# A streaming-encoder layer: chunk scores alternated tile by tile, the fp32 norm moved to ScalarE, and the affine of the norm moved later on GpSimd

### What does this kernel compute?

```python
def hybrid_mixer(x, positions, w_in, lam_vecs, lambda_init, subln_g, rel_bias, w_o):
    h = x @ w_in                                   # q, k, v of both head groups
    ya = diff_attention(rope(qa), rope(ka), va)    # 4 heads, pairs of 64, values 128, chunk-causal
    yb = chunk_rel_attention(qb, kb, vb, rel_bias) # 8 heads of 64, own chunk and the 8 before
    return concatenate([ya, yb]) @ w_o

x = layer_norm(alpha * x + hybrid_mixer(x), ln1)                 # norm 0 below
x = layer_norm(alpha * x + memory_cross_attention(x, mem), ln2)  # norm 1 below
x = layer_norm(alpha * x + square(relu(x @ w_up)) @ w_down, ln3)
```

### What was edited?

1. `DIFF_UNITS`: within each group of differential attention the diagonal (masked) key block comes first, then blocks 0 to g-1.
2. `chunk_kts`: the key tiles of a chunk group are taken as 4G-4, 4G, 4G-3, 4G+1, 4G-2, 4G+2, 4G-1, 4G+3: a tile without bias and one with bias in turn (4G-1 has both bias and mask). In chunk attention the list runs `A m+2, V m, A m+3, V m+1`.
3. `ln` on DVE becomes one small product (minus mean times reciprocal deviation, four columns). A new unit `xn` lets ACT write the bf16 normalized tile straight from X; a new unit `xh` lets ACT write the fp32 normalized tile in place, and POOL's affine follows that.
4. The fills hold `xn` for norm 0, group 0, spread as fills, and no affine; all affines stand in `cross_order`. There each `xh` and `af` comes behind the units that wait for the bf16 tiles, and one or two more units (`up 0 0 1`) move forward.
5. `vo`: the first unit of a group waits for three heads, multiplies six of the eight key and head blocks, and waits for the fourth head only then.

```diff
-DIFF_UNITS = [("d", g, h, i) for p in range(4) for h in range(4) for g in DIFF_SEQ[2 * p:2 * p + 2] for i in range(g + 1)]
+DIFF_UNITS = [("d", g, h, i) for p in range(4) for h in range(4) for g in DIFF_SEQ[2 * p:2 * p + 2]
+              for i in [g] + list(range(g))]
 def chunk_kts(G):
-    return list(range(max(0, 4 * G - 4), 4 * G + 4))
+    if G == 0:
+        return [0, 3, 1, 2]
+    return [kt for n in range(4) for kt in (4 * G - 4 + n, 4 * G + n)]
...
         if G == 0:
-            c += wo + [(("ln", 0, 0), 0.0, 0)] + [(("af", 0, t), 0.0, 0) for t in range(4)]
+            c += wo + [(("ln", 0, 0), 0.0, 0)] + [(("xn", 0, t), 1.0, 0) for t in range(4)]
...
-        if m + 2 < len(ATT):
+        if N_DIFF <= m and m + 2 < len(ATT):
+            o.append(("A", m + 2))
+            values(m)
+            o.append(("A", m + 3))
+        elif m + 2 < len(ATT):
             o.extend([("A", m + 2), ("A", m + 3)])
-        if not first:
+        if not first and (m < N_DIFF or m + 2 >= len(ATT)):
             values(m)
         values(m + 1)
-    return o + [f[0] for f in fills[1]] + [("ln", 0, 1)] + [("af", 0, t) for t in range(4, 8)]
+    return o + [f[0] for f in fills[1]]
...
-    def normal(ln, G):
-        return [("ln", ln, G)] + [("af", ln, t) for t in range(4 * G, 4 * G + 4)]
+    def cast(ln, G):
+        return [("ln", ln, G)] + [("xn", ln, t) for t in range(4 * G, 4 * G + 4)]
+    def affine(ln, G):
+        return [(k, ln, t) for t in range(4 * G, 4 * G + 4) for k in ("xh", "af")]
...
-    o += scores(0, wo[8:9], wo[9:12]) + values_around(0, turn(0, 1))
-    o += scores(1, wo[12:13], normal(0, 2) + normal(1, 0) + wo[13:15]) + values_around(1, turn(0, 2)) + wo[15:16]
-    o += scores(2, turn(1, 0), normal(0, 3) + normal(1, 1)) + values_around(2, turn(0, 3))
-    o += scores(3, turn(1, 1) + ups[:1], normal(1, 2)) + values_around(3, turn(1, 2)) + normal(1, 3)
-    return o + ups[1:] + turn(1, 3)
+    o += affine(0, 0) + scores(0, wo[8:9], cast(0, 1) + wo[9:10] + affine(0, 1) + wo[10:12])
+    o += values_around(0, turn(0, 1))
+    o += scores(1, wo[12:13], cast(0, 2) + cast(1, 0) + wo[13:14] + affine(0, 2) + wo[14:15])
+    o += values_around(1, turn(0, 2)) + wo[15:16] + affine(1, 0)
+    o += scores(2, turn(1, 0), cast(0, 3) + cast(1, 1)) + values_around(2, turn(0, 3)) + affine(0, 3) + affine(1, 1)
+    o += scores(3, turn(1, 1) + ups[:2], cast(1, 2)) + values_around(3, turn(1, 2)) + cast(1, 3)
+    return o + ups[2:5] + affine(1, 2) + ups[5:] + turn(1, 3) + affine(1, 3)
...
-                        emptied(e, *[("z", G, h) for h in range(4)])
+                        emptied(e, *[("z", G, h) for h in range(3)])
...
-                    for half in range(2):
-                        j = chain(PS[b + half], [(PX[:, c, ts], VP[:, c, half * 512:(half + 1) * 512]) for c in range(8)])
+                    for cs in (range(6), range(6, 8)):
+                        if t % 4 == 0 and cs[0] == 6:
+                            emptied(e, ("z", G, 3))
+                        for half in range(2):
+                            for c in cs:
+                                j = e.matmul(PS[b + half], PX[:, c, ts], VP[:, c, half * 512:(half + 1) * 512],
+                                             start=c == 0, stop=c == 7)
...
-                    for i in range(4):
-                        e.wait_ge(s_xh[ln], 4 * G + i + 1)
-                        e.copy(xn[ln][i], X[4 * G + i]).then_inc(s_xn[ln], 1)
+                elif k == "xn":
+                    ln, t = it[1:]
+                    e.wait_ge(s_rstd[ln], t // 4 + 1)
+                    e.wait_ge(s_nmr[ln], t // 4 + 1)
+                    if t >= 4 and t % 4 == 0:
+                        ready(e, ("tr", ln, t // 4 - 1, 1))
+                    e.activation(xn[ln][t % 4], X[t], AF.Identity, scale=rstd[:, ln, t:t + 1],
+                                 bias=nmr[:, ln, t:t + 1]).then_inc(s_xn[ln], 1)
+                elif k == "xh":
+                    ln, t = it[1:]
+                    e.wait_ge(s_xn[ln], t + 1)
+                    e.activation(X[t], X[t], AF.Identity, scale=rstd[:, ln, t:t + 1],
+                                 bias=nmr[:, ln, t:t + 1]).then_inc(s_xh[ln], 1)
...
-                    for t in range(4 * G, 4 * G + 4):
-                        e.tensor_scalar(X[t], X[t], mv[:, ln, t, 0:1], rstd[:, ln, t:t + 1], ALU.subtract,
-                                        ALU.mult).then_inc(s_xh[ln], 1)
+                    e.scalar_tensor_tensor(nmr[:, ln, 4 * G:4 * G + 4], mv[:, ln, 4 * G:4 * G + 4, 0], -1.0,
+                                           rstd[:, ln, 4 * G:4 * G + 4], ALU.mult, ALU.mult).then_inc(s_nmr[ln], 1)
```

9 lines of the change are left out of this document (4 added, 5 removed).

### What does the profiler show before the change?

How to read it: one execution, slowest core, us unless ns; L and a number is a source line. 1 busy time by engine, 2 the same in 40 slices (tenths; PEclk the granted TensorE clock), 3 DMA queues, 4 the chain that set the end, 5 groups by cost and what they waited for, 6 DMA issues and landing times.

```text
span 1265.6 us, 19235 instructions; the slowest of 8 cores (1261.0 to 1265.6 us)
## 1 busy us (share of the span) xinstructions
PE 1068.8 (84%) x6810; PEld 548.3 (43%) x6912; DVE 634.7 (50%) x953; ACT 471.0 (37%) x639; POOL 311.3 (25%) x252
## 2 busy tenths in 40 slices
PE   3999888889876674566898768999999999999994
PEld 1444554555653332233443434444444444444441
DVE  2445235364635644334476775883333333333897
ACT  3442655555654434344514254430022012002442
POOL 3446000000110003200503957850000000000577
PEclk9999999999989676667799789999999999999998
DMA  9905211020776620000300041214044040402122
GB/s 144 190 1 81 55 18 17 2 34 1 94 108 121 160 54 1 1 1 2 100 1 1 1 67 30 38 34 67 1 67 60 8 66 1 67 1 34 67 84 116
DMA packets 40811, 63.13 MB, mean 50 GB/s; under 512 B 2192, under 2 KB 28176, under 8 KB 40720
## 3 DMA queue, kind: packets, MB, share of 16 engines
q0 software_dynamic: 31760, 38.28, 21.0%
q1 hardware_dynamic: 8960, 23.63, 5.4%
HBM read 89.68 MB, written 8.39 MB: 77 GB/s over the span
## 4 chain that ended last, share of the span: by engine, by line
PE 71%; DVE 13%; issue 7%; ACT 6%; POOL 2%; DMA 1%; DVEq 1%; ACTq 0%; POOLq 0%
PE psall L696 61%; PE psall L783 3%; DVE arena L1299 2%; PE psall L755 2%; ACT arena L987 2%; ACT arena L993 2%; DVE psall L1231 2%; PE psall L763 1%; PE psall L702 1%; DVE arena L1292 1%; DMA arena<-x 1%; PE psall L795 1%; PE psall L869 1%; DVE arena L1140 1%; POOL arena L637 1%
## 5 line engine op out<-in xcount | busy, mean ns | idle before, releaser
L696 PE MATMUL psall<-arena 128*128 128x512 bf16 (+1 forms) x3738 | 843.3, 382 | 46.9 <-DVE arena L1318 8.6
L696 PEld LDWEIGHTS psall<-arena 128*128 128x128 bf16 x3840 | 375.8, 100 | 487.4 <-issue 86.6
L1043 ACT ACTIVATE arena<-psall 128x1024 f32<-128x1024 f32 x64 | 65.4, 1024 | 304.2 <-PE psall L696 294.7
L987 ACT ACTIVATE arena<-psall 128x1024 bf16<-128x1024 f32 (+1 forms) x144 | 131.4, 975 | 82.8 <-PE psall L755 82.7
L1324 DVE TENSOR_TENSOR arena<-arena 128x1024 bf16<-128x1024 f32 x64 | 99.8, 1569 | 109.3 <-ACT arena L1043 109.3
L993 ACT ACTIVATE arena<-psall 128x1024 bf16<-128x1024 f32 (+3 forms) x112 | 74.9, 702 | 89.1 <-DVE psall L1231 77.8
L637 POOL TENSOR_TENSOR arena<-arena 128x1024 f32<-128x1024 f32 x32 | 80.1, 2504 | 99.7 <-ACT arena L1016 99.7
L783 PE MATMUL psall<-arena 128*128 128x129 bf16 x1088 | 79.8, 223 | 20.3 <-POOL arena L664 9.6
L1349 DVE TENSOR_TENSOR arena<-arena,psall 128x1024 f32<-128x1024 f32 x47 | 57.3, 1219 | 71.1 <-PE psall L696 71.1
L783 PEld LDWEIGHTS psall<-arena 128*128 128x128 bf16 x1088 | 67.5, 99 | 40.4 <-issue 34.1
L639 POOL TENSOR_TENSOR arena<-arena 128x1024 f32<-128x1024 f32 x32 | 80.0, 2499 | 4.9 <-POOL arena L637 0.4
(11 more groups left out here) (115 smaller groups left out, 743.8 us busy)
## 6 DMA issues: line engine op xcount, KB each, us to landing
arena<-x SPq DMA_DIRECT2D x4, 2048.0 KB, 15.6
arena<-w_up POOLq DMA_DIRECT2D x8, 1024.0 KB, 13.1
arena<-w_down POOLq DMA_DIRECT2D x8, 1024.0 KB, 11.1
out<-arena SPq DMA_DIRECT2D x15, 512.0 KB, 2.6
arena<-w_in POOLq DMA_DIRECT2D x6, 1024.0 KB, 11.8
arena<-x POOLq DMA_DIRECT2D x16, 256.0 KB, 20.3
arena<-lnp SPq DMA_DIRECT2D x3, 1024.0 KB, 11.0
arena<-arena SPq DMA_DIRECT2D x32, 64.0 KB, 6.2
```

The lines of the kernel that those rows point to most:

```text
L696: i = e.matmul(out, lhs, rhs, start=n == 0, stop=n == len(pairs) - 1)
L987: empties(e.activation(p[:, :, 0:w], pspair(b)[:, :, 0:w], AF.Exp, scale=0.125), it)
L1043: empties(e.activation(rl[n % 2].rearrange("p (t n) -> p t n", t=2), pspair(b), AF.Relu), it)
```

### What were the times without the change?

| | us |
|---|---|
| median of 3 runs | 1266.07 (1265.47 to 1266.79) |
| the profiled execution, its own time | 1267.16 |
| its span, slowest core (core 4) | 1265.6 |
| spans of the 8 cores | 1261.0 to 1265.6 |
| busy: PE, DVE, ACT, POOL | 1068.8, 634.7, 471.0, 311.3 |
| chain that ended last: PE, DVE, issue, ACT, POOL | 71%, 13%, 7%, 6%, 2% |

### Faster or slower?

The kernel now needs 2.5% less time.

The changed kernel takes 1233.94 us (median of 4 runs, 1233.0 to 1234.96) against 1266.07: ratio 0.9746, 95% interval 0.9729 to 0.9763. The forecast was 1231.0 with a range of 1209 to 1250 and 0.94 on faster. The time is inside the likeliest case's own range (1220 to 1242); the sum of the terms was 35.1 us, and the kernel gained 32.1 by the medians and 33.3 on the profiled execution.

A forecast was written before the change was run, and what follows sets the result against it. PE was the engine to follow, busy 1068.8 of 1265.6 us, with chunk attention bound by a score-bias-exponential-slot chain. Terms -6 - 17.6 + 8.5 - 20 = -35.1 us on 1267.16 gave 1232, as median 1231; range 1209 to 1250.

The forecast's parts named there:

- likeliest case: Whole kernel: the sum of all terms holds, 1231 us, spanning 1220 to 1242 by itself; chance 0.61.
- Term 1: Differential attention: masked unit first shortens PE's waits for POOL's memset; -6 us, bounds -9 and +2.
- Term 2: Chunk attention: moving the affine out removes PE's 21.65 us wait on POOL; net -17.6 us, bounds -21.7 and -14.0.
- Term 3: Chunk attention: scores one at a time, biased units no longer overlapping, cost +8.5 us; bounds -10 and +17.
- the walk: Chunk attention: new order stepped through by instruction durations; plain group 8.42 to 9.1 us, with output projection 13.9 to 14.4.
- The rival in which the interleave pays: Chunk attention: ACT's waits on the bias shrink, making the score-order term -10; 1212.5 us, chance 0.17.
- The rival of an exponential lost in each pair: Chunk attention: score matmuls come an exponential later in 56 pairs, 57 us in place of 8.5; 1279 us, chance 0.05.
- Term 4: Cross attention: norm passes off DVE and vo split shorten four long PE waits; -20 us, bounds -26 and -5.
- The rival in which the change only moves the wait to ACT: Cross attention gains only 5 us: xn and xh on ACT make PE wait 3 to 5 us each; 1246 us, chance 0.17.
- The price list behind this term: Cross attention: norm pass priced at 1.26 us on DVE alone, 2.3 beside POOL, 1.24 on ACT.
- Term 5: Rest of the MLP: POOL ends its affine some 20 us later against PE's work; no effect.

The follow-up runs named there:

- a_diag_last: The changed kernel with the masked diagonal block again closing its group in differential attention; 1237.8 us.
- a_chunk_as_before: The changed kernel with chunk attention's key tiles in a row and score units in pairs, as before the change; 1216.5 us.
- b_affine_late: The kernel before, with only the affine of norm 0, group 0 moved to the start of cross attention; spans 1251.0 and 1253.1 us on cores 0 and 1.
- a_stats_later: The changed kernel with the statistics of the eight wo units in chunk attention put behind the next bias on DVE; 1220.3 us.
- n_stats_later: The changed kernel with chunk attention's old order, and the statistics of the eight wo units behind the next bias on DVE; 1219.4 us.
- a_norm_on_dve: The changed kernel in its new order, but the norm again as four DVE passes, with ACT's short cast for xn and no xh; 1257.0 us.

### Why was the prediction right, and where it was not?

**Term 1, the diagonal first: right.** Forecast -6; the stretch lost 5.7, and undoing it costs 3.9 by the time, 4.6 by the stretch. The waits for the memset fell to the 2 us named. What the term left out is that waits for the combine are 3.7 us more than in a_diag_last.

**Term 2, the affine leaves: right, too careful.** Forecast -17.6, between -21.7 and -14.0. From before to a_chunk_as_before, chunk attention lost 20.8. The affine alone gives 17.2 (b_affine_late), not the 14.0 that the rows seemed to say: what was left of the wait is 4.09 us, for DVE's combine, and not 7.65 up to the end of ACT's exponential. The next 3.6 come with the rest of the change, the norm off DVE above all. Of the wait of 21.65 only 0.9 us came back, so nearly nothing of the four `xn` shows: I had let the gaps between exponentials hide 1 of their 5.0 us, and they hid about 4.

**Term 3, one key tile at a time: the step that missed.** Forecast +8.5 with a bound of +17 (its own parts, 4 x 0.7, 8 x 0.5 and 1.5, add up to 8.3); measured +14.9 in chunk attention (203.6 - 188.7) and +17.5 in the time. Cut at the transposes that close a group, medians of eight cores:

| us | G = 0 | eight projections and the groups among them | last two groups |
|---|---|---|---|
| changed | 38.0 | 148.4 | 16.7 |
| a_chunk_as_before | 35.5 | 136.8 | 15.6 |
| a_stats_later | 37.9 | 135.6 | 16.7 |
| n_stats_later | 35.4 | 135.1 | 15.6 |
| changed - a_chunk_as_before | 2.5 | 11.6 | 1.1 |
| forecast of that | 1.5 | 5.4 | 1.4 |

The group without a fill came out as walked: from the score at 583.66 to the one at 592.89 is 9.23 us, forecast 9.1. The groups with an output projection did not. "14.4 by the same walk: residual and statistics on DVE (about 2.9 us) still stand ahead of the next bias" named the right instructions and made them too cheap: the middle column is 6.2 us over its forecast. a_stats_later takes the statistics out from ahead of the bias and gives 12.8 us back in that column and none in the others. The biased unit behind a projection holds the slot of the next 256-column unit, and those are the units whose waits fell by 10.5 us. In the order of before the same edit gives 1.7. There a second bias comes right behind the first, and the waits of the 128-column units, 7.7 us longer, fit that the statistics now hold that one. What the walk had no term for at all is the time PE loses to short runs of value products, 9.2 us of being busy. It doesn't simply add to the waits: with the statistics moved it is still there (PE is busy for 137.52 us in a_stats_later), and the alternation costs only 4.2.

The rival in which the interleave pays is refuted for this kernel: waits for exponentials went up, from 28.8 to 35.4 us. With the statistics moved they are 25.7, where the order of before then has 33.8, so its reason was sound; the alternation still costs 4.2 us there. The rival of an exponential lost in each pair (57 us) did not come either.

**Term 4, cross attention: right in sum and in most parts.** Forecast -20, measured -21.7. PE's idle time fell to 9.5 us, forecast about 9. Seen are the new wait at G = 3 (2.25, forecast 2.4), the split worth 4.3 in the stretch, and no wait of PE on L1319 over 1.2. The waits at `vo` are shorter than forecast, 1.0 to 1.4 us where 2 to 3 were named. Too low was what DVE's norm passes cost, since the sum priced the two waits and 3 us less for the clock: with the norm back on DVE cross attention grows by 20.3. The rival in which the change only moves the wait to ACT holds for that one place at 2.25 us, not for three of 3 to 5.

The price list behind this term was misread. It had a pass on DVE at 1.26 us alone and 2.3 beside POOL. Instruction by instruction it is 0.81 alone and 2.8 to 2.9 beside POOL's affine; the mean over the program is 1480 ns in a_norm_on_dve. On ACT no pass takes less than 1227 or more than 1261 ns, beside POOL or not; their means:

```profile
L1037 ACT ACTIVATE arena<-arena 128x1024 bf16<-128x1024 f32 x32 | 37.5, 1232 | 10.8 <-DVE arena L1325 8.1 <-PE psall L915 2.7
L1042 ACT ACTIVATE arena<-arena 128x1024 f32<-128x1024 f32 x28 | 32.4, 1236 | 0.0
```

The Trainium skill (ScalarE: Activation LUTs, "Rules for kernel authors") keeps plain adding and multiplying on VectorE. For a pass that runs without POOL the trace agrees, 0.81 us on DVE against 1.23 on ACT. By that rule a_norm_on_dve should not lose to the changed kernel; it lost 23.1 us. The measurement decides: here many passes met POOL's affine, DVE was the engine whose evictions PE waited for, and ACT had the time.

**Term 5: right.** The rest of the MLP takes 432.2 us before and after. POOL is later than "some 20 us", though: its last affine starts 2.4 us behind the end of cross attention on core 4 before (836.3 against 833.9) and 37.2 behind it now (837.4 against 800.2), 35 us later against PE's work, and still nothing waits for it.

That the forecast of 1231 came within 3 us was partly luck: term 3 was too small by 6.4 in the stretch, and terms 2 and 4 were too careful by 3.2 and 1.7.

**What stays open.** Why cross attention is 3.3 us shorter in a_chunk_as_before and n_stats_later gives that back is known only as far as the clock, next section. That alternated keys alone and one score at a time alone each lose over 10 us was measured, but only the state with both was traced to the statistics. How much the short runs of value products cost by themselves was not measured, nor was a norm on DVE kept apart from POOL's affine.

### What carries over to other kernels?

Walk a reordering through every in-order queue it touches, and walk the groups with extra work in them as carefully as the plain one: the plain group came out to 0.1 us, the others missed by 6. Put long work that nobody waits for soon (statistics, affine) behind the short instruction that leads to a free PSUM slot; it gave 13.6 us in one order, and nothing in another. Read a price from single instructions and look at what ran beside each; a mean over four hid 0.81 and 2.9 us behind 1.26. A net gain of 2.5% hid a part that lost 1.4%: measure the parts of a change one by one.

### What did the runs show of the hardware?

**A pause of the same length cost a different clock on different cores.** In a_chunk_as_before the wait at the scores of G = 3 is 2.20 us on core 0 and on core 1. The 38 matmuls behind it, on core 0 and then on core 1:

```profile
722.47 10.05 PE L705 MATMUL psall<-arena 128*128 128x512 bf16 x38 [2.20 <-ACT arena L1054]
722.68 8.36 PE L705 MATMUL psall<-arena 128*128 128x512 bf16 x38 [2.20 <-ACT arena L1054]
```

That is 264 ns against 220 a piece; core 1 has a granted clock of 1.00 from 717 to 737 us, the full level of 2.4 GHz. In the changed kernel, where the same 38 take 10.05 us, it is 0.91 from 735 to 755. Seven of the eight cores of a_chunk_as_before have cross attention in 196.4 to 196.6 us; core 0 has 200.2, but chunk attention in 186.2 against 188.4 to 189.3 on the others, so that the sum is nearly the same. n_stats_later has cross attention in 199.8 to 200.0 on all eight, but chunk attention in 189.7 on cores 0 and 2 and in 186.5 to 187.1 on the others, so there even the sum differs by 3 us between cores of one execution. A difference of 2 to 3 us between two orders can thus be the clock's and not the order's.

**A norm pass on DVE takes three and a half times as long beside POOL's affine, and POOL pays too.** The first and the fourth pass of the first four in the earlier trace rows, one operation of POOL beside the second four, and one that no pass meets, all of the kernel before:

```profile
682.57 0.81 DVE L1299 TENSOR_SCALAR arena<-arena 128x1024 f32<-128x1024 f32 x1
684.74 2.85 DVE L1299 TENSOR_SCALAR arena<-arena 128x1024 f32<-128x1024 f32 x1
...
689.76 2.81 POOL L637 TENSOR_TENSOR arena<-arena 128x1024 f32<-128x1024 f32 x1
700.79 2.35 POOL L637 TENSOR_TENSOR arena<-arena 128x1024 f32<-128x1024 f32 x1
```

Of the 32 passes 17 take 0.80 to 0.81 us and 12 take 2.83 to 2.87, with three between. POOL's operation goes from 2.35 to 2.81 beside them. The same pass on ACT shows no such split (1.23 to 1.26 us).
